# A four-layer hybrid block: order of the MLP products, of the first layer's memory values, and of the means behind the norms

**Profiler page.** The page is one execution under the profiler, slowest core; times in us unless marked ns, Lnnn a source line. Parts: engine busy times, 40 slices in busy tenths (PEclk is TensorE's granted clock), DMA queues, the critical chain, the costliest instruction groups (busy, mean ns, idle before and its releaser), DMA issues.

```text
span 1361.4 us, 18749 instructions
## 1 busy us (share of the span) xinstructions
PE 1324.0 (97%) x7309; PEld 1131.1 (83%) x7309; DVE 867.1 (64%) x1151; ACT 718.8 (53%) x1186; POOL 123.0 (9%) x158
## 2 busy tenths in 40 slices
PE   6979999999999999999999999999999999999998
PEld 5868888887887888888988778888888887788887
DVE  4865665657545665657775666666676755666665
ACT  5764554546574554546544455555565444555553
POOL 2102000003201200002101020000111000100000
PEclk9999999999999999999999999999999998999999
DMA  9434656546524656456622156555466312555651
GB/s 375 155 124 158 229 169 204 178 162 216 173 75 131 207 173 203 169 173 201 227 89 72 58 178 191 188 190 191 126 205 209 94 63 64 174 190 189 188 187 45
DMA packets 62328, 224.43 MB, mean 165 GB/s; under 512 B 7193, under 2 KB 7329, under 8 KB 62241
## 3 DMA queue, kind: packets, MB, share of 16 engines
q1 hardware_dynamic: 59616, 214.23, 47.8%
q0 software_dynamic: 1904, 6.82, 1.6%
q10 hardware_dynamic: 720, 2.19, 0.4%
HBM read 222.16 MB, written 1.05 MB: 164 GB/s over the span
## 4 chain that ended last, share of the span: by engine, by line
PE 84%; DVE 8%; ACT 4%; POOL 2%; issue 2%; DMA 0%; ACTq 0%; POOLq 0%; DVEq 0%
PE ps L277 16%; PE ps L323 15%; PE ps L282 15%; PE ps L281 15%; PE ps L327 8%; PE ps L433 3%; PE ps L468 2%; PE ps L330 2%; PE ps L491 2%; DVE wlo L1545 2%; PE ps L797 2%; PE ps L329 1%; DVE xn L1584 1%; ACT xn L1020 1%; PE ps L472 1%
## 5 line engine op out<-in xcount | busy, mean ns | idle before, releaser
L1545 DVE TENSOR_TENSOR wlo<-raw,whi 128x1024 fp32r<-128x1024 f32 (+1 forms) x402 | 479.7, 1212 | 275.3 <-ACT whi L983 273.4
L983 ACT ACTIVATE whi<-raw 128x1024 fp32r<-128x1024 f32 (+1 forms) x409 | 423.9, 1048 | 281.1 <-PE ps L323 178.6
L323 PE MATMUL ps<-XT,whi 128*128 128x512 f32 x896 | 318.6, 399 | 0.0
L327 PE MATMUL ps<-XT,wlo 128*128 128x256 f32 x896 | 251.7, 281 | 0.0
L323 PEld LDWEIGHTS ps<-XT,whi 128*128 128x128 f32 x896 | 168.5, 188 | 40.9
L277 PE MATMUL ps<-whi,HT_hi 128*128 128x512 f32 (+1 forms) x512 | 194.3, 379 | 1.5 <-DVE wlo L1545 1.0
L282 PE MATMUL ps<-whi,HT_lo 128*128 128x512 f32 (+1 forms) x512 | 192.7, 376 | 0.0
L281 PE MATMUL ps<-wlo,HT_hi 128*128 128x512 f32 (+1 forms) x512 | 192.5, 376 | 0.0
L327 PEld LDWEIGHTS ps<-XT,wlo 128*128 128x128 f32 x896 | 169.3, 189 | 1.3
L277 PE MATMUL ps<-whi,XT 128*128 128x512 f32 (+1 forms) x304 | 122.2, 402 | 6.9 <-DVE wlo L1545 4.6
L282 PE MATMUL ps<-whi,XT 128*128 128x512 f32 (+1 forms) x304 | 117.9, 388 | 0.0
(11 more groups left out here) (254 smaller groups left out, 1831.3 us busy)
## 6 DMA issues: line engine op xcount, KB each, us to landing
raw<-in_w_m SPq DMA_DIRECT2D x152, 512.0 KB, 4.0
raw<-in_w_n SPq DMA_DIRECT2D x108, 512.0 KB, 4.3
raw<-in_w_c SPq DMA_DIRECT2D x48, 512.0 KB, 4.3
raw<-in_w_o SPq DMA_DIRECT2D x32, 512.0 KB, 3.4
raw<-in_w_kv SPq DMA_DIRECT2D x16, 512.0 KB, 4.4
raw<-in_w_b SPq DMA_DIRECT2D x16, 512.0 KB, 4.3
raw<-in_w_w SPq DMA_DIRECT2D x16, 512.0 KB, 5.3
raw<-in_w_a SPq DMA_DIRECT2D x12, 512.0 KB, 8.9
```

Source lines behind the costliest of these rows:

```text
L323: m = pe.matmul(outs[f][:, :], hi[:, j, at], both, start=(k == 0), stop=False)
L327: pe.matmul(outs[f][:, 0:T], lo[:, j, at], XT[0][:, k, :], start=False, stop=False)
L983: act.activation(whi[:, g % NSPLIT, 0:w], raw[:, g % NRAW, 0:w], ACT.Copy).then_inc(split_hi, 1)
L1545: dve.tensor_tensor(wlo[:, g % NSPLIT, 0:w], raw[:, g % NRAW, 0:w], whi[:, g % NSPLIT, 0:w].bitcast(F32), ALU.subtract).then_inc(split_lo, 1)
```

**Old kernel.**

- time, median of 3 runs: 1363.76 us (1359.71 to 1364.89)
- profiled execution: its time, its span: 1363.56 us, 1361.4 us
- TensorE products, busy: 1324.0 us, 97% of the span, 7309 instructions
- VectorE busy: 867.1 us, 64%
- ScalarE busy: 718.8 us, 53%
- GpSimd busy: 123.0 us, 9%
- mean granted TensorE clock: 0.991
- share of the chain that ended last: TensorE 84%, VectorE 8%, ScalarE 4%, GpSimd 2%

**Task.**

```python
def rms_norm(x, g):
    return x * rsqrt(mean(x * x, axis=-1) + 1e-6) * g

def memory_group(xq, mem, g_mem, w_kv, q_gain, k_gain):      # 4 heads of 128
    k, v = split(rms_norm(mem, g_mem) @ w_kv, 2)
    q, k = rms_norm(xq per head, q_gain), rms_norm(k per head, k_gain)
    return softmax(q @ k.T / sqrt(128)) @ v

def first_block(x, mem, ...):
    for layer in (0, 1):
        h = rms_norm(x, norm_mix[layer])
        y_mix, xq = rglru_group(h, ...) if layer == 0 else fox_group(h, ...)
        y_mem = memory_group(xq, mem, ...)
        x = x + concat([y_mix, y_mem]) @ w_out[layer]
        x = x + square(relu(rms_norm(x, norm_mlp[layer]) @ w_mlp_in[layer])) @ w_mlp_out[layer]

def second_block(x, ...):
    for l in (0, 1):
        proj = rms_norm(x, norm_mix[l]) @ w_in[l]
        o_hg = hgrn2_mixer(parts of proj)      # ends in an rms_norm per head, times silu(gate)
        o_nsa = nsa_mixer(parts of proj)       # compressed, selected and window attention
        x = x + concat([o_hg, o_nsa]) @ w_out[l]
        g, u = split(rms_norm(x, norm_ffn[l]) @ w_ffn_in[l], 2)
        x = x + (silu(g) * u) @ w_ffn_out[l]
```

**Modification.** In the wide inner MLP product, the four products of 512 columns of a contraction tile come first and the four of 256 behind them (in the last contraction tile the other way round). The values of the first layer's memory are taken a contraction tile at a time: four tiles, the transposes of the keys, two tiles, the first scores, the last two tiles. VectorE splits two units ahead of the scans and two more between the second and third scan, where the keys' sums of squares now stand too. Mean and epsilon move from GpSimd to VectorE (in every norm, with the 1/D folded into ScalarE's squares, and in all the sums per head), so that GpSimd has one step, the power. In layers 2 and 3 the output gates and the normalised rows of the recurrence are taken token tile by token tile, and the second tile's transposes come behind the attention. ScalarE rounds the recurrence's output before it moves the transposed keys. The remaining lines pass the width of a mean to the callers.

```diff
             def by_feature(names, banks, srcs, wide, behind=None):
                 outs = [fill(n, b) for n, b in zip(names, banks)]
+                at = lambda f: slice(f * P, (f + 1) * P)
                 for i, src in enumerate(srcs):
                     g, hi, lo, w = unit(src, 2)
                     for j in range(2):
                         k = 2 * i + j
                         both = XT2[:, k, :, :].rearrange("p s t -> p (s t)")
+                        begun = 1 if j == 0 and g else None
+                        if not wide:
+                            for f, name in enumerate(names):
+                                m = products(outs[f][:, 0:T], hi[:, j, at(f)], lo[:, j, at(f)], XT[0][:, k, :],
+                                             XT[1][:, k, :], k == 0, k == KT - 1, begun if f == 0 else None)
+                                if k == KT - 1:
+                                    close(name, m)
+                            continue
+                        if k == KT - 1:
+                            for f in range(len(names)):
+                                pe.matmul(outs[f][:, 0:T], lo[:, j, at(f)], XT[0][:, k, :], start=False, stop=False)
                         for f, name in enumerate(names):
-                            at = slice(f * P, (f + 1) * P)
-                            begun = 1 if j == 0 and f == 0 and g else None
-                            if not wide:
-                                m = products(outs[f][:, 0:T], hi[:, j, at], lo[:, j, at], XT[0][:, k, :], XT[1][:, k, :],
-                                             k == 0, k == KT - 1, begun)
-                            elif k < KT - 1:
-                                m = pe.matmul(outs[f][:, :], hi[:, j, at], both, start=(k == 0), stop=False)
-                                if begun is not None:
-                                    m.then_inc(unit_used, begun)
-                                    state["used"] += 1
-                                pe.matmul(outs[f][:, 0:T], lo[:, j, at], XT[0][:, k, :], start=False, stop=False)
-                            else:
-                                pe.matmul(outs[f][:, 0:T], lo[:, j, at], XT[0][:, k, :], start=False, stop=False)
-                                m = pe.matmul(outs[f][:, :], hi[:, j, at], both, start=False, stop=True)
+                            m = pe.matmul(outs[f][:, :], hi[:, j, at(f)], both, start=(k == 0), stop=(k == KT - 1))
+                            if begun is not None and f == 0:
+                                m.then_inc(unit_used, begun)
+                                state["used"] += 1
                             if k == KT - 1:
                                 close(name, m)
+                        if k < KT - 1:
+                            for f in range(len(names)):
+                                pe.matmul(outs[f][:, 0:T], lo[:, j, at(f)], XT[0][:, k, :], start=False, stop=False)
                     if behind and i in behind:
                         behind[i]()
...
             mem_kv(0, "mk", [0, 1])
-            mem_kv(0, "mv", [2, 3], {2: lambda: mem_keys(0)})
+            mem_values = by_tile(["mv0.0", "mv0.1"], (2, 3), [a["w_kv0"][4 + u] for u in range(4)], tok(MX))
+            for _ in range(4):
+                next(mem_values)
+            mem_keys(0)
+            for _ in range(2):
+                next(mem_values)
             mem_ready(0, 2)
...
             attend(["ma0"], {"ma0": mem_spec(0)}, {1: lambda: mem_ready(0), (2, 2): lambda: (pe.wait_ge(ev("ylo"), 1), next(out_left)),
-                                                   (3, 2): lambda: next(out_left)})
+                                                   (3, 2): lambda: next(out_left)},
+                   first=lambda: (next(mem_values), next(mem_values)))
...
-                def hgrn_rows():
-                    for tt in range(TT):
-                        pe.wait_ge(ev("hrow"), 2 * i + tt + 1)
-                        out_rows(f"hr{L}", tt, 0)
+                def hgrn_rows(tt):
+                    pe.wait_ge(ev("hrow"), 2 * i + tt + 1)
+                    out_rows(f"hr{L}", tt, 0)
...
+                hgrn_rows(1)
                 hgrn_read()
...
             def squares(tt, h, src):
-                act.activation(xn[:, tt, h * BLK:(h + 1) * BLK], src[:, h * BLK:(h + 1) * BLK], ACT.Square,
+                act.activation(xn[:, tt, h * BLK:(h + 1) * BLK], src[:, h * BLK:(h + 1) * BLK], ACT.Square, scale=D ** -0.5,
                                accum_out=sm("ssq", 4)[:, 2 * tt + h:2 * tt + h + 1]).then_inc(ev("ssq"), 1)
...
-            mem_keys_in(0)
             act.wait_ge(ev("yrow"), 1)
             act.activation(HT[0][:, 0, :, :].rearrange("p f t -> p (f t)"), slot(4, 1024), ACT.Copy).then_inc(ev("yhi"), 1)
+            mem_keys_in(0)
...
-            def rstd(src, n, width, event=None, over=1.0):
-                chain(pool, "p_chain", pool.tensor_scalar(src, src, 1.0 / width / over ** 2, EPS / over ** 2, ALU.mult, ALU.add))
+            def rstd(src, n, event=None):
                 m = pool.tensor_tensor(src, src, powc[0:src.shape[0], 0:n], ALU.pow)
...
             def norm(k):
                 for tt in range(TT):
-                    s0, s1 = sm("ssq", 4)[:, 2 * tt:2 * tt + 1], sm("ssq", 4)[:, 2 * tt + 1:2 * tt + 2]
-                    pool.wait_ge(ev("ssq"), 4 * k + 2 * tt + 1)
-                    chain(pool, "p_chain", pool.tensor_scalar(s0, s0, 1.0 / D, EPS, ALU.mult, ALU.add))
-                    pool.wait_ge(ev("ssq"), 4 * k + 2 * tt + 2)
-                    chain(pool, "p_chain", pool.tensor_scalar(s1, s1, 1.0 / D, s0, ALU.mult, ALU.add))
+                    s1 = sm("ssq", 4)[:, 2 * tt + 1:2 * tt + 2]
+                    pool.wait_ge(ev("mean"), 2 * k + tt + 1)
                     pool.tensor_tensor(s1, s1, powc[:, 0:1], ALU.pow).then_inc(ev("rstd"), 1)
...
             def norm_rows(k, tt, src):
+                s0, s1 = sm("ssq", 4)[:, 2 * tt:2 * tt + 1], sm("ssq", 4)[:, 2 * tt + 1:2 * tt + 2]
+                dve.wait_ge(ev("ssq"), 4 * k + 2 * tt + 2)
+                dve.tensor_scalar(s1, s1, EPS, s0, ALU.add, ALU.add).then_inc(ev("mean"), 1)
                 dve.wait_ge(ev("rstd"), 2 * k + tt + 1)
...
+            def means(dst, width, over=1.0):
+                return dve.tensor_scalar(dst, dst, 1.0 / width / over ** 2, EPS / over ** 2, ALU.mult, ALU.add)
...
-            def fox_sums(n, dst, sq, hd):
+            def fox_sums(n, dst, sq, hd, over=1.0):
                 dve.wait_ge(ev("sqf"), 2 * n)
-                dve.tensor_reduce(dst, sq.rearrange("p (n d) -> p n d", d=hd), AX.X, ALU.add).then_inc(ev("fsum"), 1)
+                step(dve.tensor_reduce(dst, sq.rearrange("p (n d) -> p n d", d=hd), AX.X, ALU.add))
+                means(dst, hd, over).then_inc(ev("fsum"), 1)
...
-            splits(fills["mk0.0"].pos)
+            splits(fills["mk0.0"].pos + 1)
             dve.wait_ge(ev("bsq"), 1)
             step(dve.tensor_tensor(uc, uc, s8, ALU.mult))
             for f in range(4):
-                if f < 3:
-                    splits(fills["mk0.0"].pos + f)
+                if f == 2:
+                    splits(fills["mk0.0"].pos + 3)
+                    fox_sums(2, sm("rk8", 8), hq(8, P).rearrange("p n d -> p (n d)"), P)
                 step(dve.tensor_tensor_scan(om[:, f * T:(f + 1) * T], decay[:, f * T:(f + 1) * T],
                                             uc[:, f * T:(f + 1) * T], 0.0, ALU.mult, ALU.add))
...
-            fox_sums(2, sm("rk8", 8), hq(8, P).rearrange("p n d -> p (n d)"), P)
             splits(fills["mk0.1"].pos + AHEAD)
-            splits(fills["mv0.1"].pos)
...
             rglru_lo()
+            splits(fills["mv0.1"].pos)
             soft(["ma0"], {1: second_gains, 3: lambda: rows_out(["ma0"], "ma0", 0, xn[:, 0, 512:1024])}, True)
...
                 def gates():
-                    for n, tt in enumerate((1, 0)):
+                    for tt in range(TT):
                         ps = full(f"hg{L}.{tt}")
-                        dve.wait_ge(ev("hgt"), 2 * i + n + 1)
+                        dve.wait_ge(ev("hgt"), 2 * i + tt + 1)
                         g_ = sg[:, tt * BLK:(tt + 1) * BLK]
                         free(f"hg{L}.{tt}", dve.scalar_tensor_tensor(g_, g_, 1.0, ps[:, :], ALU.add, ALU.mult), True)
+                        hgrn_rows(tt)
```

More of the change, by code:

```diff
@@ L939, in _ @@
                      (9, 1): cmp_probs, (10, 1): lambda: cmp_out(0), (10, 2): lambda: cmp_out(1),
-                     12: hgrn_rows}, (6, 6), weave, other_heads)
+                     12: lambda: hgrn_rows(0)}, (6, 6), weave, other_heads)
                 def last_rows(tt):
@@ L1370, in gates_in @@
                 def gates_in():
-                    for tt in (1, 0):
+                    for tt in range(TT):
                         ps = full(f"hg{L}.{tt}")
@@ L1438, in roots @@
             def roots(items):
-                for name, w, n, hd, over in items:
+                for name, w, n in items:
```

(44 more changed lines are left out.)

**Effect.** Run time stayed within half a per cent, down by 0.22%.

The changed kernel takes 1360.59 us (median of 20 runs, 1354.97 to 1363.4) against 1363.78 us before (median of 20 runs, 1359.71 to 1365.99). The ratio is 0.9978, with a 95% interval of 0.9968 to 0.9987: 3.2 us faster. The forecast was 1357.5 us, 6.2 us faster; the time lies in the stated range, the gain is half of what was forecast.

What follows compares the result with a forecast made beforehand. TensorE was taken to bound the kernel, busy 1324 of 1361 us; streams 2 to 3 us, norms about 2 and first layer about 1.5 were summed to 6 us, giving 1357.5 us, range 1351 to 1363.

Steps and rivals of the forecast that it cites:

- net gain about 1.5 us: First layer: earlier weight split and one GpSimd step fewer, against a new wait for the keys' scaling; about 1.5 us faster.
- gap of 2.36 us: First layer: TensorE idles 2.36 us because the split it needs queues behind a scan; the earlier split removes this.
- GpSimd step of 1.10 us: First layer: the keys' scaling waits 6.25 us for the reduction and two GpSimd steps; GpSimd loses one, of 1.10 us.
- a wait for the keys: First layer: keys are turned after two units of values, where TensorE would wait some 3.9 us for the scaling.
- the last unit of values: First layer: the last unit of the memory's values then fills TensorE's wait for the first maxima.
- the lower clock: Products behind the new keys' wait run slower and the streams gain nothing: about 1367 us; chance of ending slower 0.06.
- The streams: MLP products: four wide then four narrow cost about 1.39 us against 1.40 for four pairs, over 256 groups: 2 to 3 us.
- The norms: Seven norms where TensorE waits: the root follows about 0.3 us sooner for the second token tile, about 2 us in all.
- the new order of gates and rows: Recurrent layers: the second turn still waits for the bank the compressed branch frees, so the new order gains nothing.

**Why the gain was half of the forecast.**

**The main cause.** The kernel became 3.2 us faster (ratio 0.9978) because the order of the MLP's products and the means on VectorE gave about what they were forecast to give, and the first layer's part took some of it back instead of adding to it: TensorE ran longer at half clock (1.2 GHz, the lower of its two levels) behind two long waits there. With the first layer put back as it was, the changed kernel took 1357.84 us (ratio 0.9952), 6 us less than the kernel before. The stretch from the memory's norm to the first MLP's is 87.86 us before, 89.40 with the change and 87.61 without its first layer.

**The step that failed: "net gain about 1.5 us" in the first layer.** The forecast let a gap of 2.36 us and a GpSimd step of 1.10 us go, a wait for the keys come, and the last unit of values fill the wait behind the first scores. Half of it was seen: the gap of 2.36 us went, and the keys' transposes wait 3.69 us (3.9 forecast). Two things were missed. First, the last unit of values behind the first scores fills the wait for the first maxima (of the attention's scores), but VectorE now makes two weight splits in a row ahead of the third maxima, and TensorE waits 2.35 us for the third turn (the transposes of the third part of the attention's weights). TensorE's waits from the last unit of the keys to the third turn come to 0.91 + 2.36 + 0.98 + 1.10 + 2.22 + 0.51 = 8.08 us before and 0.91 + 0.29 + 3.69 + 0.26 + 0.42 + 2.35 = 7.92 us after: moved, not removed. Second, both long waits were followed by half clock, where before one was: 3.4 us of lost work for 1.8. The difference of 1.6 us is about the loss of this stretch (1.5 us against the kernel before, 1.8 us against the changed kernel without this part). The forecast had named the lower clock as the way to end slower, and had left it out of the likeliest sum; that was the error, as the wait had already been worked out. The lost work is an estimate, one minus the granted clock times the length of each stretch.

**That the clock and not the chains took the time is shown** by products that nobody reads, put into TensorE's waits: the changed kernel with them took 1354.95 us (ratio 0.9926), the granted clock stayed at 1.00 from 60 to 103 us, where the changed kernel's fell to 0.66, and the first layer's stretch fell from 89.40 to 86.71 us. The Trainium skill, "TensorE: Matmul & The Clock Gate", section "What's actually happening", has the throttled clock as the default, half of the full one, which activity lifts; the rows agree with the two levels, and show the full one held through the waits while TensorE was given products.

**The clock of all runs says the same.** Each run has its mean granted clock on record. One minus it, times the run's time, averages 12.5 and 12.8 us in two groups of 17 runs of the kernel before, 15.2 us in the changed kernel, 12.7 us in the changed kernel without its first layer's part, and 5.9 us with the waits filled. This is a rough estimate of what half clock costs. By it the changed kernel loses some 2.5 us more than the kernel before, most of the 3.0 us by which the gain fell short, and with the old first layer it loses no more.

**The streams: right.** Forecast 2 to 3 us, from 0.01 us less for four wide and four narrow products. The new order alone took 1359.96 us (ratio 0.9969), with the four MLP stretches 3.18 us shorter, and a contraction tile takes 1.402 us instead of 1.412.

**The norms: right in their path, and not settled to the microsecond.** Forecast 0.3 us for the second token tile in seven norms, about 2 us. From squares to scaled rows the trace shows 2.50 us instead of 2.79, and the means alone took 1359.85 us (ratio 0.9969), 4.0 us less than the kernel before, of which 1.8 us can be placed in stretches with as much half clock as before. Part of the rest is the clock: the kernels with the new order alone and with the means alone lose 11.2 us each by the estimate above, so that some 2.4 us of the gain of either is left when the clock is taken out.

**Layers 2 and 3: the new order of gates and rows gives nothing, as forecast.** The kernel before with this part alone took 1363.67 us against 1364.13 (ratio 0.9999, interval 0.9988 to 1.0010). The second turn still starts when the compressed branch frees its bank. Our own later theory, that this part costs 1.3 to 3 us through a longer half clock behind it, is not borne out by this time. Layer 2's mixer, though, takes 175.09 to 176.71 us in the three profiles with this part, and 173.63 to 174.31 us in the four without it; filling the waits of the changed kernel brought it to 173.92. So a cost of about 1 us in layer 2 is likely and not shown.

**What stays open.** The ratios of the parts do not multiply to that of the whole: 0.9969 x 0.9969 x 1.0005 x 0.9999 = 0.9942, against 0.9978. The intervals of a single ratio are 0.2 to 0.25% wide, and the half clock comes at different places in different profiles: layer 2's mixer took from 173.63 to 176.71 us, and runs of the changed kernel lay between 1355 and 1363.4 us. Taking the clock out by the estimate above, the changed kernel is 5.6 us faster than the kernel before, and the gains and losses of the four parts alone sum to 3.1 us: nearer, and now too little instead of too much. The estimate also fails to show the first layer's loss where that part stands alone (12.0 us, against 12.5 before), though its stretch is 1.70 us longer. No run here ties these to one cause.

**What to carry to other kernels.**

When work is moved into or out of the waits of TensorE, add up the waits before and after on the whole stretch and look at which single ones become long: a wait can cost more than its own length, as the products behind it may run at half clock. Here waits of 2.22, 2.35 and 3.69 us were followed by it; a wait of 2.36 us was not in one profile, and was in four others (2.36 to 2.38 us), so read the granted clock behind each wait. If a wait can't be removed, moving real work into it is the natural try; here even 43 products that nobody reads, in six places, made the kernel about 0.5% faster. Gains read from rows inside a stretch that TensorE bounds alone (0.01 us, 256 times) held: 2.6 us by the rows, 3.2 us measured in the stretches.

**What the runs showed of the hardware that was not expected.**

The granted clock also fell where the records show TensorE busy: it was 0.57 from 748 to 752 us in the kernel before. The timeline of TensorE there, layer 2, compressed scores:

```profile
744.27 1.95 PE L849 MATMUL ps<-small,mixf 64*128 64x15 f32 x16
746.15 1.10 PE L491 MATMUL ps<-scr 128*128 128x64 f32 x8
747.19 1.13 PE L468 MATMUL ps<-mixf 64*128 64x256 f32 x4
...
748.80 0.63 PE L281 MATMUL ps<-wlo,XT 128*128 128x512 f32 x1
```

No recorded wait precedes the products of 0.63 us; what precedes them are products of 15 and 64 columns, and of 256 on 64 rows. With the waits filled, the rows show the half clock in this place in layers 2 and 3 (0.51 from 743 to 750 us) and, but for the last microseconds, nowhere else.

The clock column misses the start of the program. It says 1.00 from 10 to 18 us in the kernel with the waits filled, where products of 512 columns last 0.63 us, as they do at half clock everywhere else; they last 0.39 from about 19.6 us on. All kernels here start so.

The GpSimd power step of the keys, on 128 x 8 values, took 1.65 us before and 1.95 us after. With that and VectorE's own step of 0.17 us, removing the 1.10 us step ahead of it in the keys' chain gave less than that step: from the sum's start to the keys' scaling it was 4.17 us before (76.52 to 80.69) and 3.48 after (75.84 to 79.32), 0.69 us less.
